# Differential attention: units placed beside the columns of later heads' queries and keys

**Profile.** The page is one execution under the profiler, slowest core; times in us unless marked ns, Lnnn a source line. Parts: engine busy times, 40 slices in busy tenths (PEclk is TensorE's granted clock), DMA queues, the critical chain, the costliest instruction groups (busy, mean ns, idle before and its releaser), DMA issues.

```text
span 2581.2 us, 34916 instructions
## 1 busy us (share of the span) xinstructions
PE 2444.8 (95%) x14062; PEld 2072.4 (80%) x14062; DVE 1597.9 (62%) x2791; ACT 1057.4 (41%) x1783; POOL 0.2 (0%) x4
## 2 busy tenths in 40 slices
PE   6999998997889999989999988899999999999998
PEld 5888886885668888868888865799998988899987
DVE  8777766248567776387523365555675866766757
ACT  3222324226642223242222254544545555455563
POOL 0000000000000000000000000000000000000000
PEclk9999999999999999999999988999999999999999
DMA  6555541220015554214522221255443533444422
GB/s 272 196 196 196 196 163 66 98 82 1 33 70 196 196 196 181 97 69 192 196 98 90 91 83 47 88 180 185 159 172 114 181 118 128 157 146 150 148 108 86
DMA packets 48832, 349.70 MB, mean 135 GB/s; under 512 B 5408, under 2 KB 5536, under 8 KB 6816
## 3 DMA queue, kind: packets, MB, share of 16 engines
q1 hardware_dynamic: 48672, 347.48, 36.7%
HBM read 346.41 MB, written 1.05 MB: 135 GB/s over the span
## 4 chain that ended last, share of the span: by engine, by line
PE 88%; DVE 7%; ACT 3%; issue 2%; DMA 1%; SPq 0%; DVEq 0%; ACTq 0%
PE ps L422 25%; PE ps L423 24%; PE ps L424 24%; PE ps L538 2%; PE ps L618 1%; PE ps L665 1%; PE ps L620 1%; PE ps L619 1%; DVE small L1656 1%; DVE w_lo L1494 1%; PE ps L652 1%; ACT w_hi L1026 1%; PE ps L772 1%; DVE uT L1520 1%; PE ps L632 1%
## 5 line engine op out<-in xcount | busy, mean ns | idle before, releaser
L1026 ACT ACTIVATE w_hi<-ring 128x1024 fp32r<-128x1024 f32 x504 | 533.4, 1060 | 1228.3 <-PE ps L424 1158.2
L1494 DVE TENSOR_TENSOR w_lo<-ring,w_hi 128x1024 fp32r<-128x1024 f32 x504 | 615.9, 1223 | 606.8 <-ACT w_hi L1026 604.0
L422 PE MATMUL ps<-u_hi,w_hi 128*128 128x512 f32 (+1 forms) x1744 | 638.0, 366 | 30.2 <-DVE u_lo L1509 27.8
L423 PE MATMUL ps<-u_lo,w_hi 128*128 128x512 f32 (+1 forms) x1744 | 633.2, 363 | 0.0
L424 PE MATMUL ps<-u_hi,w_lo 128*128 128x512 f32 (+1 forms) x1744 | 630.6, 362 | 0.0
L422 PEld LDWEIGHTS ps<-u_hi,w_hi 128*128 128x128 f32 x1744 | 330.6, 190 | 90.2 <-issue 33.9
L424 PEld LDWEIGHTS ps<-u_hi,w_lo 128*128 128x128 f32 x1744 | 330.6, 190 | 54.7
L423 PEld LDWEIGHTS ps<-u_lo,w_hi 128*128 128x128 f32 x1744 | 330.8, 190 | 50.1 <-issue 0.5
L1482 DVE CUSTOM_DVE_ANT_0 waste<-ring,condb,cols 128x1024 f32<-128x1024 f32 x280 | 346.5, 1278 | 8.3 <-DMA ring<-in_wk 8.3
L422 PE MATMUL ps<-uh,w_hi 128*128 128x256 f32 x1184 | 340.4, 287 | 10.1 <-DVE ul L1793 5.6
L424 PE MATMUL ps<-uh,w_lo 128*128 128x256 f32 x1184 | 329.6, 278 | 0.0
(11 more groups left out here) (297 smaller groups left out, 2654.2 us busy)
## 6 DMA issues: line engine op xcount, KB each, us to landing
ring<-in_wk SPq DMA_DIRECT2D x324, 1024.0 KB, 4.8
hT<-in_x SPq DMA_DIRECT2D x1, 2048.0 KB, 17.7
htabs<-in_htabs SPq DMA_DIRECT2D x1, 1152.0 KB, 7.3
condb<-in_crow SPq DMA_DIRECT2D x1, 1024.0 KB, 5.4
out_t<-uT SPq DMA_DIRECT2D x2, 512.0 KB, 2.7
trig<-in_trig SPq DMA_DIRECT2D x3, 256.0 KB, 5.2
wuk<-in_uk SPq DMA_DIRECT2D x2, 256.0 KB, 5.3
wuv<-in_uv SPq DMA_DIRECT2D x2, 256.0 KB, 6.2
```

Source lines behind the costliest of these rows:

```text
L422: mm(bank, hi, x_hi, start=first, stop=False)
L423: mm(bank, hi, x_lo, start=False, stop=False)
L1026: f(half_hi(K, 0, HALF), ringed(n, K % 2 * HALF, (K % 2 + 1) * HALF), ACT.Copy).then_inc(whi_ready, 1)
L1494: tt(half_lo(K, 0, HALF), ringed(HALF_SLOT[K], K % 2 * HALF, (K % 2 + 1) * HALF), half_hi(K, 0, HALF).bitcast(F32), ALU.subtract).then_inc ...
```

**Old kernel.**

- time, median of 3: 2585.63 us (2581.3 to 2585.86)
- profiled execution, its time: 2583.04 us
- its span: 2581.2 us
- TensorE matmul busy: 2444.8 us (95%)
- VectorE busy: 1597.9 us (62%)
- ScalarE busy: 1057.4 us (41%)
- mean granted TensorE clock: 0.982
- first and last scores of the attention (line 732): 577.6 and 662.3 us
- 560 to 700 us: TensorE's transposes waiting for VectorE's probabilities (L652 for L1675): 17.5 us, 22 times
- 560 to 700 us: TensorE's scores waiting for VectorE's last rope (L732 for L1637): 3.1 us, once
- maxima (L1656), 512 and 256 keys, mean of one: 683 and 416 ns
- last instruction of the probabilities (L1675), 512 and 256 keys: 752 and 485 ns

**Reference program.**

```python
def attend(qb, kb, vb):
    sc = jnp.einsum('blhid,bkhid->bihlk', qb, kb, preferred_element_type=jnp.float32) * scale
    p = jax.nn.softmax(sc, axis=-1)
    p = p[:, 0] - lam_full * p[:, 1]
    o = jnp.einsum('bhlk,bkhd->blhd', p.astype(vb.dtype), vb)
    o = rmsnorm(o, subln) * (1.0 - lambda_init)
    return o.reshape(o.shape[0], o.shape[1], DA_HEADS * DA_V_DIM)

q, k, v = project(h)        # t @ w_in, cut into q, k and v of 1024 columns each
qc, kc, vc = project(hc)
q, k = apply_rope(q, cos, sin), apply_rope(k, cos, sin)
k_all = jnp.concatenate([kc, k], axis=1)
v_all = jnp.concatenate([vc, v], axis=1)
y = sweep_query_blocks(lambda i, qb: attend(qb, k_all, v_all), q) @ w_out
yc = attend(qc, kc, vc) @ w_out
```

**Modification.** Only columns 0, 1 and 2 of q and k come ahead of the units; they are now in the order q0, k0, q1, k1 and so on (`da_tile`), and the weight stream follows. The other 13 columns are cut into halves, and one half is issued at the end of each of the units 0 to 25. A column's turn (`turn_column`) goes through bank 6 and follows in the next even unit. While columns use the banks 0 and 1, all units have their scores in the banks 2 and 3, and all transposes go to bank 5. Scores of unit u+1 are issued ahead of the transposes of unit u, after the exponentials of unit u; from unit 27 on there are two pairs of banks again. The sum of squares of head h is issued after unit 4h+7, its root, norm and split run beside the units that follow, and the squares lie in the q tile of the head and no longer in `osq`.

```diff
+        DA_BESIDE = 2 * (2 * DA_HEADS - 3)
+        def da_tile(n):
+            m = n // 2 + DA_HEADS * (n % 2)
+            return qk[:, m * TT:(m + 1) * TT]
+        def da_banks(u):
+            return ps[0:2] if u > DA_BESIDE and u % 2 else ps[2:4]
...
-                    project(14, TT)
+                    def turn_column(n):
+                        nonlocal rots
+                        pe.wait_ge(a_free, first + n + 1 + (16 if n > 1 else 0))
+                        if rots:
+                            pe.wait_ge(rot_free, rots)
+                        mm(ps[6][:, 0:S], tab("swap_pair"), da_tile(n)[:, 0:S], start=True, stop=True).then_inc(rot_done, 1)
+                        rots += 1
                     for s in range(4):
-                        def rope_tile(t, s=s):
-                            m = 4 * s + t
-                            pe.wait_ge(a_free, first + m + 1)
-                            rotate("swap_pair", qk[:, m * TT:m * TT + S])
-                        values(4, after=rope_tile)
-                    pe.wait_ge(rope_ready, 16)
-                    pe.wait_ge(a_free, a)
-                    specs = []
-                    for h, qt, klo in DA_UNITS:
-                        def scores(banks, h=h, qt=qt, klo=klo):
-                            for i in range(2):
-                                r = slice(64 * i, 64 * i + 64)
-                                last = mm(banks[i][:, 0:TT - klo], qk[r, h * TT + qt * P:h * TT + (qt + 1) * P],
-                                          qk[r, (8 + h) * TT + klo:(9 + h) * TT], start=True, stop=True)
-                            return last
-                        specs.append(dict(
-                            scores=scores, kt=(TT - klo) // P, col=qt * P, first=qt == 0,
-                            prob=lambda b, kt: mix[:, DA_PROB + b * 1024 + kt * P:DA_PROB + b * 1024 + (kt + 1) * P],
-                            value=lambda kt, h=h, klo=klo: mix[:, DA_V_AT + (klo // P + kt) * D + h * P:DA_V_AT + (klo // P + kt) * D + (h + 1) * P],
-                            pt=lambda b, kt: mix[:, DA_PT + b * 512 + kt * P:DA_PT + b * 512 + (kt + 1) * P]))
-                    softmax_units(specs)
-                    for h in range(DA_HEADS):
-                        pe.wait_ge(o_free, ofree - DA_HEADS + h + 1)
-                        if h >= 2:
-                            pe.wait_ge(hr_ready, hss - 1)
-                        mm(bankV[h % 2][:, 0:TT], tab("ones"), osq[:, h * TT:(h + 1) * TT],
+                        values(4, after=turn_column if s == 0 else None, count=2)
+                    project(1, TT)
...
+                    def scores(u):
+                        h, qt, klo = DA_UNITS[u]
+                        if qt == 0:
+                            pe.wait_ge(rope_ready, 2 * h + 2)
+                        if u == DA_BESIDE + 1:
+                            pe.wait_ge(a_free, a)
+                        elif u:
+                            pe.wait_ge(e_ready, u if u <= DA_BESIDE else u - 1)
+                        for i in range(2):
+                            r = slice(64 * i, 64 * i + 64)
+                            last = mm(da_banks(u)[i][:, 0:TT - klo], qk[r, h * TT + qt * P:h * TT + (qt + 1) * P],
+                                      qk[r, (8 + h) * TT + klo:(9 + h) * TT], start=True, stop=True)
+                        last.then_inc(s_full, 1)
+                    def turn(u):
+                        pe.wait_ge(p_ready, u + 1)
+                        if u:
+                            pe.wait_ge(pt_ready, u)
+                        n = DA_PROB + u % 2 * 1024
+                        for kt in range((TT - DA_UNITS[u][2]) // P):
+                            last = nc.tensor.transpose(ps[5][:, kt * P:(kt + 1) * P],
+                                                       mix[:, n + kt * P:n + (kt + 1) * P], tab("ident"))
+                        last.then_inc(pt_full, 1)
+                    def blend(u):
+                        h, qt, klo = DA_UNITS[u]
+                        pe.wait_ge(pt_ready, u + 1)
+                        if u == 0:
+                            pe.wait_ge(a_free, first + 18)
+                        if qt == 0 and h >= 2:
+                            pe.wait_ge(hr_ready, h - 1)
+                        n = DA_PT + u % 2 * 512
+                        kts = (TT - klo) // P
+                        for kt in range(kts):
+                            v_at = DA_V_AT + (klo // P + kt) * D + h * P
+                            last = mm(ps[4 if h % 2 else 7][:, qt * P:(qt + 1) * P], mix[:, v_at:v_at + P],
+                                      mix[:, n + kt * P:n + (kt + 1) * P], start=kt == 0, stop=kt == kts - 1)
+                        last.then_inc(o_done, 1)
+                    def head_sum(h):
+                        nonlocal hss
+                        pe.wait_ge(o_free, h + 1)
+                        mm(ps[4 if h % 2 else 7][:, 0:TT], tab("ones"), da_tile(2 * h),
                            start=True, stop=True).then_inc(hs_done, 1)
                         hss += 1
+                    units = len(DA_UNITS)
+                    scores(0)
+                    for u in range(units):
+                        if u <= DA_BESIDE:
+                            scores(u + 1)
+                        elif u + 2 < units:
+                            scores(u + 2)
+                        turn(u)
+                        if u:
+                            blend(u - 1)
+                        if u % 2 == 0 and u <= DA_BESIDE:
+                            turn_column(u // 2 + 2)
+                        if u == DA_BESIDE:
+                            scores(u + 2)
+                        if u < DA_BESIDE:
+                            half_column(bankA[(a - 1) % 2] if u % 2 else bank_a(), u % 2, TT, u_hi, u_lo, TT)
+                        if u % 4 == 3 and u >= 7:
+                            head_sum(u // 4 - 1)
+                    blend(units - 1)
+                    ofree += DA_HEADS
+                    head_sum(DA_HEADS - 1)
                     project_out(TT)
...
+                    def qk_column(n):
+                        tiles(1, lambda m, bank: f(da_tile(n), bank[:, :], ACT.Copy))
+                    qk_column(0)
+                    qk_column(1)
                     for s in range(4):
                         value_tiles(4, lambda t, bank, s=s: f(
                             mix[:, DA_V_AT + t * D + s * 256:DA_V_AT + t * D + (s + 1) * 256], bank[:, 0:256], ACT.Copy))
-                    v += 16
+                    qk_column(2)
                     specs = []
-                    for h, qt, klo in DA_UNITS:
-                        def spec(b, i, w=TT - klo):
+                    for u, (h, qt, klo) in enumerate(DA_UNITS):
+                        def spec(b, i, w=TT - klo, u=u):
                             if i is None:
-                                return ps[5 + b][:, 0:w], mix[:, DA_PT + b * 512:DA_PT + b * 512 + w]
+                                return ps[5][:, 0:w], mix[:, DA_PT + b * 512:DA_PT + b * 512 + w]
                             n = DA_PROB + b * 1024 + i * 512
-                            return ps[2 * b + i][:, 0:w], mix[:, n:n + w]
+                            return da_banks(u)[i][:, 0:w], mix[:, n:n + w]
                         specs.append(spec)
                     def head_out(h, bank):
                         f(uT[:, h * TT:(h + 1) * TT], bank[:, :], ACT.Copy)
-                        return f(osq[:, h * TT:(h + 1) * TT], bank[:, :], ACT.Square)
-                    softmax_units(specs, 2, DA_QK ** -0.5, head_out)
-                    def head_high(h):
-                        act.wait_ge(hn_ready, h + 1)
-                        f(u_hi[:, h * TT:(h + 1) * TT], uT[:, h * TT:(h + 1) * TT], ACT.Copy).then_inc(ohi_ready, 1)
-                    for h in range(DA_HEADS):
+                        return f(da_tile(2 * h), bank[:, :], ACT.Square)
+                    def head_root(h):
                         act.wait_ge(hs_done, h + 1)
                         if h >= 2:
                             act.wait_ge(hn_ready, h - 1)
                         b = (h % 2) * TT
-                        rms_inverse(hr[:, b:b + TT], bankV[h % 2][:, :], DA_V).then_inc(hr_ready, 1)
-                        if h:
-                            head_high(h - 1)
-                    head_high(DA_HEADS - 1)
+                        rms_inverse(hr[:, b:b + TT], ps[4 if h % 2 else 7][:, :], DA_V).then_inc(hr_ready, 1)
+                    def head_high(h):
+                        act.wait_ge(hn_ready, h + 1)
+                        f(u_hi[:, h * TT:(h + 1) * TT], uT[:, h * TT:(h + 1) * TT], ACT.Copy).then_inc(ohi_ready, 1)
+                    def da_beside(u):
+                        if 2 <= u <= DA_BESIDE and u % 2 == 0:
+                            qk_column(u // 2 + 2)
+                        if u >= 8 and u % 4 == 0:
+                            head_root(u // 4 - 2)
```

(101 more changed lines are left out.)

**Predicted.** TensorE was taken to bound the stretch. 26 units at 196 us, plus 4 for the start, 17 for the last six units, 6 and 2 for sums, gave 225 against 181 us: +44, predicted 2630 us, range 2606 to 2662.

**Effect.** Slower: a run takes 3.1% more time than it did.

The kernel became slower: 2664.14 us median (2660.08 to 2667.3) against 2583.47 us before in the same comparison, a ratio of 1.0311 (95% interval 1.0293 to 1.0329). That is 80.7 us more. The profiled execution spans 2659.2 us, 78.0 us more than the one before.

What follows compares the result with a forecast made beforehand.

Steps and rivals of the forecast that it cites:

- The chain of a unit: Units beside columns: start of wide scores to maxima factor 2.50 us, to transposes 1.72 more; narrow about 2.9, head mean 3.5.
- That VectorE and ScalarE have room beside the half column: Units beside columns: VectorE's weight halves, ropes, norms and ScalarE's copies, roots fit beside the half column, should add nothing.
- The clock: Stretch of units with columns: clock may dip in new idle time, a third of the stretch, costing 10 to 20 us more.
- the same work before: Kernel before: 13 columns 71 us, turns 4, units 91, a wait ahead of them 3, sums 11.5; 181 us.
- The start and the end of the stretch: Around the 26 units: 4 us for the start, 17 us for the last six units, 2 us for the last sum.
- 26 units of 7.5 us: Units beside columns: chain 3.5 us mean, transposes and blend 1.15, half a turn 0.15, half column 2.7; 196 us for 26.
- the last six units and the last sum: End of the stretch: 17 us for six units at the old pace, 2 us for the last head sum.
- the part behind the transposes: Each unit beside columns: transposes and blend about 1.15 us, half a turn 0.15, half column 2.7; seven sums 6 us separately.
- That the head sums behind the units would go: Behind the units: eight head sums took 11.5 us before; after, 6 us for seven sums and 2 us for the last.
- The rival: Units beside columns: chain overlaps columns, 17 us of waits and several us of sums go, about 2562 us; faster given 0.07.

**Why the direction was right and the size too small.**

**The main cause.** In the kernel after, TensorE waited in every unit for a chain that no column covered. The scores of the next unit were issued immediately ahead of the transposes of this one, and VectorE, in order, took the maxima of the next unit and only then made the probabilities that the transposes need; the half column stood behind this gap and not in it. The waits for the probabilities rose from 17.5 to 76.7 us, and the kernel from 2583.5 to 2664.1 us. With VectorE's two steps exchanged and nothing else, the kernel took 2577.6 us and these waits 9.7 us; with the half column moved into the gap and nothing else it took 2590.5 us and they were 9.6 us. In both the granted clock of the units also rose, from 0.88 to 0.97 and 0.95, so their gains hold the clock's share. What the chain costs without it shows in the kernel after with three useless products in each gap: at a granted clock of 0.98 it took 2641.7 us, still some 60 us above before.

**The chain of a unit, from the start of the scores to the transposes behind them, forecast at 4.2 us in wide units (512 keys) and 3.5 in the mean: right.** It measured 4.22, 3.26, 2.86 and 3.82 us over the four query tiles of a head, 3.54 in the mean. It could be added up from the trace of before, since its pieces kept their durations in the new order (maxima of 512 keys 683 and 686 ns, last instruction of the probabilities 752 ns in both).

**That VectorE and ScalarE have room beside the half column: right.** They were busy for 100 and 81 of 237.8 us. With the probabilities ahead of the maxima the first 30 units, with all ropes, norms and roots that stand beside them, took 166.5 us, of which VectorE was busy for 112 and ScalarE for 88.

**The clock, left out of the sum as a dip that may cost 10 to 20 us more: the step that failed.** The forecast added the stretch up to 225 us against 181 us for the same work before, 44 us more, and so came to 2630 us; it took the columns at the full rate. The trace showed 0.88 granted over the 26 units. Behind about half of the gaps it fell to the lower level of 1.2 GHz (0.50 from 655.6 to 658.3 us), and the matmuls of a column came 0.43 instead of 0.23 us apart. With three useless products in each gap the stretch got 0.98 and the kernel 2641.7 us, 18 us less by the two ratios; by the traces of the two kernels the slower parts come to 24 us. It belonged into the sum: the gaps were certain once the chain was. It does not make the whole miss: with 20 us for the clock the sum gives 2650 us, and the other 14 us are sizes at the start and the end of the stretch and small terms, given below.

The Trainium skill, in "TensorE: Matmul & The Clock Gate", section "Loop structure matters more than you think", says that the loop nest decides whether matmuls keep the full rate. Its bad example is a loop with a long wait for a DMA ahead of each matmul, which then runs at the lower rate. This case's traces agree, with waits for VectorE in place of the DMA: the granted clock was 0.88 with the gaps and 0.98 with products in them.

**The start and the end of the stretch: too short.** From the first scores to the last head sum the forecast was 225 us and the trace has 263 us, 38 more. (26 units of 7.5 us are 195 us, not the 196 of the forecast; that changes nothing here.) By the traces, 24 us are the slower parts behind the transposes (144.9 us against 121.4 with the clock kept up). 8 us are the last six units and the last sum, 28 instead of some 20 us; two of these units (26 and 27) still had the long chain, 2.86 and 3.82 us. 3 us are the first unit, 10.5 us from scores to transposes where 7.5 were allowed. The last 3 us are small terms: at a kept clock too, the part behind the transposes was 4.3 us in the mean where 4.0 and a share of the sums were allowed. The spans of the two kernels differ by 78 us; if all of it lies in this stretch, the same work took 185 us before, 4 more than the 181 that were forecast, which took 4 us off the miss.

**That the head sums behind the units would go: right, and small.** 12.7 us behind the last unit became 3.1 us, while seven sums of some 0.9 us moved in among the units.

**The rival, that the chain overlaps the columns and the kernel takes about 2562 us:** not what happened, and not reached by the two other orders either. With the probabilities ahead of the maxima it was 2577.6 us, 0.17% faster than before (ratio 0.9983, 0.9969 to 0.9996). So of the idle time that the change aimed at little comes back even in the better of the two.

**What the bank pair did.** The kernel before with its units untouched except for one pair of score banks took 2688.5 us, 107 us more, though nothing stood beside the units. With columns beside the units and the probabilities first, one pair did not keep the kernel from 2577.6 us; what it costs there is open, as no run has two pairs beside columns. So it is the single pair and VectorE's order together that put the chain in TensorE's way. The columns behind it hid next to nothing of it: the waits were 76.7 us with them and 81.4 us without. The granted clock was 0.88 with them and 0.61 without.

**What to carry to other kernels.**

When work is put beside a pipeline and takes a buffer from it, follow one unit through every engine in program order, and see between which two instructions of the bottleneck engine the new work stands: here 2.8 us of columns stood just outside a gap of 2.6 us in the mean. When a depth of two becomes one, the order in the helper engines that was harmless (next unit's first step, then this unit's last) can become the critical path; try it the other way round. And when a chain puts regular gaps on TensorE, put the clock into the sum and not beside it.

**What the runs showed of the hardware.**

Useless work made the kernel faster: 78 products of a table that nobody reads, three in each gap, took 18 us off, and the granted clock of the stretch rose from 0.88 to 0.98. Without them each gap but one, of 4.2 us, was 3.1 us or shorter. The same gaps cost more where less stands between them: the kernel before with one pair of banks, and no columns beside the units, was forecast at about 2645 us from durations at the full rate and took 2688.5 us, with 0.61 granted over the units. Durations on VectorE and ScalarE hardly moved with any of this: the maxima of 512 keys took 686 ns, the last instruction of the probabilities 752 ns and an exponential of 512 keys 681 to 683 ns, with 0.61, 0.88 or 0.98 granted. The wide chain was 4.22 us with 0.88 and with 0.98, and 5.17 us in most heads with 0.61, where the scores themselves ran slower.
